# Stage ends by semaphores alone, and three output tiles of the third product begun together

## The edit

All eight blocks are opened with `no_gpsimd_drain=True`, and the barrier after the clearing of the semaphores is by semaphores only. In the third product output tiles 16, 17 and 18 are computed with contraction tiles 0 to 5 first, one output tile after the other, and then with contraction tiles 6 and 7. The high part of weight 18 is made between operand tile 6 and the move of tile 7 on ScalarE, its low part at the matching place on VectorE, and the low part of weight 17 before the last merge on GpSimd.

```diff
@@ clear_sems
     nc.clear_and_free_semaphores(OPEN[first:])
-    nc.all_engine_barrier()
+    nc.all_engine_barrier(sem_only=True)
@@ norm_mix, project, ssd_states, ssd outputs, mlstm states, mlstm outputs, out_proj, ffn (as in the first)
-        block = ctx.enter_context(nc.Block())
+        block = ctx.enter_context(nc.Block(no_gpsimd_drain=True))
@@ out_proj, gpsimd
-                if i % 2 == 1 and i + 2 < NT3 and i != 2 * KD - 1:
+                if i % 2 == 1 and i + 2 < NT3:
                     low(pool, i + 2)
...
-                if i == 2 * KD - 1:
-                    low(pool, i + 2)
@@ out_proj, scalar
             for i in range(NT3):
-                if i + 2 < NT3:
+                if i + 2 < NT3 and i != 2 * KD:
                     weight(i + 2)
...
                 if i == 2 * KD - 1:
                     operand_step(2, KD - 2)
+                    weight(i + 3)
                     moved_first(KD - 1)
                     operand_step(2, KD - 1)
@@ out_proj, tensor
-            for i in range(NT3):
-                gi = i // KD
+            def ready(i):
                 pe.wait_ge(w_hi, i + 1)
                 low_done(pe, i)
                 if i >= 4:
                     pe.wait_ge(out_done, i - 3)
-                for kt in range(KD):
-                    if i % KD == 0:
-                        pe.wait_ge(a_lo, i + kt + 1)
-                    for n, (w, x) in enumerate(((wh, ah), (wh, al), (wl, ah))):
-                        m = pe.matmul(acc[:, i % 4, 0:M], w[:, i % WS, kt, :], x[:, gi % 2, kt, :],
-                                      start=(kt == 0 and n == 0), stop=(kt == KD - 1 and n == 2))
-                m.then_inc(tile_done, 1)
+
+            def product(i, kt):
+                gi = i // KD
+                if i % KD == 0:
+                    pe.wait_ge(a_lo, i + kt + 1)
+                for n, (w, x) in enumerate(((wh, ah), (wh, al), (wl, ah))):
+                    m = pe.matmul(acc[:, i % 4, 0:M], w[:, i % WS, kt, :], x[:, gi % 2, kt, :],
+                                  start=(kt == 0 and n == 0), stop=(kt == KD - 1 and n == 2))
+                if kt == KD - 1:
+                    m.then_inc(tile_done, 1)
+
+            TOGETHER = range(2 * KD, 2 * KD + WS)
+            LATE = KD - 2
+            for i in range(NT3):
+                if i not in TOGETHER:
+                    ready(i)
+                    for kt in range(KD):
+                        product(i, kt)
+                elif i == TOGETHER[0]:
+                    for j in TOGETHER:
+                        ready(j)
+                        for kt in range(LATE):
+                            product(j, kt)
+                    for j in TOGETHER:
+                        for kt in range(LATE, KD):
+                            product(j, kt)
                 if i == 3:
@@ out_proj, vector
                 if i == 2 * KD:
                     operand_step(2, KD - 2)
+                    low(dve, i + 2)
                     moved(KD - 1)
                     operand_step(2, KD - 1)
-                if i % 2 == 0 and i + 2 < NT3:
+                elif i % 2 == 0 and i + 2 < NT3:
                     low(dve, i + 2)
```

## The program it belongs to

```python
def mixer(u, lp, ...):
    proj = u @ lp['w_in']                 # z, xbc, dt, q, k, v, o, i, f, gates
    ...                                   # conv, SSD scan (two directions), mLSTM (two directions)
    y_ssd = y @ lp['w_o_ssd']
    y_ml = hm @ lp['w_o_ml']
    out = (jax.nn.sigmoid(g_ssd) * y_ssd + jax.nn.sigmoid(g_ml) * y_ml) @ lp['w_out']
    return out, new_states

def trunk_layer(h, mod, lp, states, on_grid):
    shift1, scale1, gate1, shift2, scale2, gate2 = jnp.split(mod, 6, axis=-1)
    u = rmsnorm(h, lp['norm_mix']) * (1.0 + scale1) + shift1
    mix, new_states = mixer(u, lp, ...)
    h = h + gate1 * mix
    u = rmsnorm(h, lp['norm_ffn']) * (1.0 + scale2) + shift2
    h = h + gate2 * conv_ffn(u, lp, on_grid)
    return h, new_states
```

## Baseline

| | before |
|---|---|
| median of 3 runs | 1051.63 us (1050.75 to 1057.47) |
| the profiled execution's own time | 1054.45 us |
| its span (slowest core, core 2) | 1052.7 us |
| spans of the 8 cores | 1040.8 to 1052.7 us |
| mean granted TensorE clock by core | 0.911 to 0.922 |
| TensorE matmul busy | 904.3 us, 86% |
| VectorE busy | 555.5 us, 53% |
| ScalarE busy | 431.6 us, 41% |
| GpSimd busy | 163.2 us, 15% |
| the output stage's matmuls (3 rows of 192) | 59.4, 57.2 and 57.1 us |

### One profiled run, no edit

The page is one execution under the profiler, slowest core; times in us unless marked ns, Lnnn a source line. Parts: engine busy times, 40 slices in busy tenths (PEclk is TensorE's granted clock), DMA queues, the critical chain, the costliest instruction groups (busy, mean ns, idle before and its releaser), DMA issues. The chain is left out here.

```text
span 1052.7 us, 14611 instructions; the slowest of 8 cores (1040.8 to 1052.7 us)
## 1 busy us (share of the span) xinstructions
PE 904.3 (86%) x5612; PEld 795.6 (76%) x5612; DVE 555.5 (53%) x951; ACT 431.6 (41%) x847; POOL 163.2 (15%) x192
## 2 busy tenths in 40 slices
PE   4599999989989999999865687786498878999996
PEld 1378999969979999788643576676498876988884
DVE  2534367663233344110034674457758569999984
ACT  4353322231136544120118042534554466565652
POOL 0300000000001311101151202000435301111110
PEclk9799999989989999999978686769699889999997
DMA  8733455454464767314155173550254335656620
GB/s 266 246 120 109 142 165 166 147 183 158 164 205 123 216 216 222 127 40 125 50 154 187 54 222 107 167 186 1 102 191 146 128 140 182 218 201 211 209 82 24
DMA packets 65782, 160.63 MB, mean 153 GB/s; under 512 B 6512, under 2 KB 31264, under 8 KB 64816
## 3 DMA queue, kind: packets, MB, share of 16 engines
q1 hardware_dynamic: 59728, 138.73, 42.0%
q0 software_dynamic: 5984, 20.96, 5.1%
HBM read 139.32 MB, written 20.35 MB: 152 GB/s over the span
## 5 line engine op out<-in xcount | busy, mean ns | idle before, releaser
L277 PE MATMUL acc<-uh,wh 128*128 128x274 f32 (+3 forms) x616 | 165.0, 322 | 2.1 <-issue 2.1
L1009 DVE TENSOR_TENSOR wl<-raw,wh 128x1024 fp32r<-128x1024 f32 x58 | 70.9, 1225 | 181.4 <-ACT wh L893 181.2
L277 PE MATMUL acc<-uh,wl 128*128 128x274 f32 (+3 forms) x616 | 162.8, 319 | 0.0
L277 PE MATMUL acc<-ul,wh 128*128 128x274 f32 (+3 forms) x616 | 162.7, 319 | 0.0
L277 PEld LDWEIGHTS acc<-uh,wh 128*128 128x128 f32 x616 | 114.9, 191 | 16.7 <-issue 16.5
L277 PEld LDWEIGHTS acc<-ul,wh 128*128 128x128 f32 x616 | 115.9, 191 | 0.0
L277 PEld LDWEIGHTS acc<-uh,wl 128*128 128x128 f32 x616 | 115.6, 191 | 0.0
L893 ACT ACTIVATE wh<-raw 128x1024 fp32r<-128x1024 f32 x58 | 61.4, 1061 | 106.0 <-DMA raw<-in_w_in_ch 98.1
L2648 PE MATMUL acc_o<-a_hi,wh_o 128*128 128x274 f32 x192 | 59.4, 309 | 13.1 <-DVE a_lo L2674 11.0
L3027 DVE SCALAR_TENSOR_TENSOR y<-gp,par,y 128x128 f32<-128x128 f32 (+1 forms) x176 | 64.9, 368 | 7.2 <-ACT gp L2939 1.7
L2844 PE MATMUL uacc<-u,wh_u 128*128 128x274 f32 x176 | 52.5, 298 | 6.1 <-DVE u L3015 5.1
(11 more groups left out here) (412 smaller groups left out, 1911.8 us busy)
## 6 DMA issues: line engine op xcount, KB each, us to landing
raw<-in_w_in_ch SPq DMA_DIRECT2D x53, 512.0 KB, 5.7
raw_u<-in_w_up SPq DMA_DIRECT2D x44, 512.0 KB, 4.5
raw<-in_w_ada SPq DMA_DIRECT2D x38, 512.0 KB, 6.1
raw<-in_w_o SPq DMA_DIRECT2D x24, 512.0 KB, 3.9
raw_d<-in_w_down SPq DMA_DIRECT2D x22, 512.0 KB, 3.7
scr_xbc<-branch POOLq DMA_DIRECT2D x10, 576.0 KB, 8.3
raw<-scr_xbc SPq DMA_DIRECT2D x9, 640.0 KB, 7.4
wa<-in_w_ada SPq DMA_DIRECT2D x10, 512.0 KB, 11.0
```

What stands on the lines that cost most here:

```text
L277: ins = pe.matmul(acc[:, bank, 0:n], w, act[:, kt, t0:t0 + n], start=(kt == 0 and s), stop=(last_k and e))
L1009: dve.tensor_tensor(lo, w, hi.bitcast(F32), ALU.subtract).then_inc(lo_done, 1)
```

## Measured

New time over old: 0.9902, so faster.

| | before | after |
|---|---|---|
| median of 7 runs each | 1053.69 us | 1045.65 us |
| ratio | 1 | 0.9902 (95% interval 0.9874 to 0.9930) |
| the profiled execution's own time | 1054.45 us | 1044.99 us |
| its span, slowest core | 1052.7 us | 1043.2 us |
| TensorE matmul busy, slowest core | 904.3 us | 900.5 us |

A forecast was written before the change was run, and what follows sets the result against it. Stages were taken as bounded by TensorE while streaming and by chains of short steps at handovers. Savings of 5 us (projection's end) plus 4.2 us (third product), 9.2 us, turn 1051.6 into 1042.4 us, range 1036 to 1049.

The forecast's parts named there:

- The two terms of the forecast: Projection stage's end, 5 us saved, and start of the third product, 4.2 us saved; together 9.2 us.
- 5 us forecast: Projection's end: of 8.2 us between last store's issue and restart, 5 us saved; other stage ends give about nothing.
- some 3 us would remain: Projection's end: two semaphore barriers at about 0.5 us each, with semaphore clearing between them, remain, some 3 us.
- the drain of the store and the second barrier: Projection's end: these were claimed to make up most of the 8.2 us between the last store's issue and restart.
- The comparison that led there: Another stage end, where GpSimd has no store in flight, passes in 0.44 us, against 8.2 us at the projection's end.
- 4.2 us forecast: Third product's start: tile 19 starts near 825.7 in place of 829.9, 4.2 us saved, all on the path.
- the 54 matmuls that the forecast counted for this: Third product, new order: 54 matmuls, about 6.9 us at 0.13, fill the wait for tiles 6 and 7.
- The wait for tile 5 stays (1.6 us).: Third product: TensorE's wait for the low part of operand tile 5 remains at 1.6 us.
- The lower clock: Third product after the waits, until 825.8: 0.23 us from matmul to matmul against 0.13, costing another 2.7 us.
- The wait of 1.3 us forecast ahead of tile 18: Third product: tile 18 waits about 1.3 us for its weights, converted after the operand step of tile 6.
- The forecast's 14.6 us: Third product, tile 16 to tile 19: the prediction states only tile 19's start, near 825.7 in place of 829.9.
- the way to the slow side: New stalls keep clock low through tiles 16 to 19; undrained store delays loads: about 1054.5 us; slower by over 1%: 0.03.

## Review

### Why the total came out as forecast, and both terms did not

The kernel takes 0.9902 of its time (0.9874 to 0.9930), about 10 us less; 9.2 us less was forecast, and the median of 1045.65 us lies in the forecast range. The main cause is the drain of GpSimd at the end of the projection stage: TensorE's idle time there fell from 9.2 to 2.4 us on all eight cores, and with the new stage ends alone it is 2.4 us too. The new order of the third product gives the smaller part, 1.5 us as the mean of the cores. The two terms of the forecast were off in opposite directions, the first 1.8 us too small and the second 2.7 us too large as a mean, so that their sum came out near the measured one is luck.

**The stage end: 5 us forecast, 6.8 measured.** The place was right: only the projection's end gains, the others stay as they were, within 0.1 us or their spread from core to core. The mis-sized step was that some 3 us would remain between the last store's issue and the restart, for two semaphore barriers and the clearing between them, out of 8.2 us. No row of the kernel before showed these 3 us; 1.4 us remain.

**What the drain waits for: misread.** The forecast put the cost down to "the drain of the store and the second barrier". It is a drain, but not of the store, and the second barrier has next to no part in it. The second barrier, made semaphore-only by itself, gave 0.1 us. The drain stands in the trace of the kernel before as one instruction of GpSimd of 6.92 us, and 6.5 us of it come after the issue of the last store is over. The store lands 2.3 us after its issue, and a wait for that landing, added to the changed kernel, made the idle time 4.6 to 5.0 us; the same wait added to the kernel before made it 11.2 us, with a drain of 6.52 us. So with the last store landed the drain still costs 6.2 to 6.6 us. The Trainium skill, "DMA: Bandwidth & Descriptors", section "Anatomy of one DMA — SWDGE (gpsimd) path", gives a fit for one transfer issued by GpSimd of 2.0 us plus its bytes over 436e3 per us. For these 256 KB that would be 2.6 us by its figures, an estimate beside the measured 2.3, and it bears out as well that the transfer is not where 6.8 us go.

**The comparison that led there.** Another stage end, that of the output stage, passes in 0.44 us with the drain in place, and the forecast explained that by there being no store in flight. The trace of the kernel before shows two other reasons. GpSimd came to that end early: its drain there was over 11 us before ScalarE ended the stage, as its 11.8 us of idle time tell too. And that drain was short: it ended 0.3 us after GpSimd's own last pass, and at the other six stage ends the drain ended within 0.1 us of what GpSimd did last. At the projection's end GpSimd comes last, 0.3 us after ScalarE's last copy, and its drain is long, so 6.5 us of it are on the path.

Why it is long only there is not shown. GpSimd issued 79 transfers in the projection's block, 3 in the output stage's and none in the other six. Spread over them, 6.5 and 0.3 us are both about 0.1 us for each, an estimate from these two lengths. That the drain grows with the number of transfers issued would fit this, but no run changed that number.

**The third product: 4.2 us forecast, 2.2 us on most cores, a loss on some.** The mechanism was right: the three output tiles fill the waits for contraction tiles 6 and 7, both gone from the trace. Of the 54 matmuls that the forecast counted for this, 15 run ahead of the wait for tile 5, as they did before, and 39 fill the two waits, which is still enough. Two steps of the sum failed.

- "The wait for tile 5 stays (1.6 us)." It is 3.6 us. The change moved GpSimd's pass over weight 17 ahead of the last merge, and there it runs together with VectorE's move of tile 5, which takes 3.45 us in place of 1.48 us. In the kernel before, the same pass stretched the move of tile 6 in the same way. With the pass put back behind the merge and all else of the change kept, the wait is 1.64 us again and the stretched move is tile 6's. This is what the Trainium skill, "SBUF — State Buffer", section "Who interferes with whom", states: a VectorE instruction with two inputs in SBUF contends with a GpSimd instruction that reads SBUF, and contention on the ports that the two engines share is an exclusive lock. The trace agrees: the stretched pair ends 0.3 us after GpSimd's pass does, and the excess of 2.0 us is most of that pass's 2.5. GpSimd's merges contend as well: the pair takes 1.48 us beside one and 1.00 us with GpSimd idle. Putting the pass back is still no gain, since a wait of 2.5 us for weight 17 comes up and the stage takes 3.4 us more.
- The lower clock was taken out of the sum whole (2.7 us). It comes back after the wait of 3.6 us: in the change, the 57 matmuls between that wait and the one ahead of tile 19 take 9.0 us, where 57 at 0.127 us are 7.2. The granted clock (third figure from the end) was 0.66 over the 5 us behind the wait, so in part at the lower of its two levels, 1.2 GHz, and 1.00 over the next 4 us:

```profile
809.00:814.00 5.00, 4.92 (x26) 4.92 (x27) 3.88 (x7) 1.88 (x4) 0.61 (x1) 0.66 0.49 181
814.00:818.00 4.00, 4.00 (x33) 3.87 (x31) 1.58 (x7) 1.77 (x4) 0.20 (x1) 1.00 0.75 262
```

The wait of 1.3 us forecast ahead of tile 18 did not appear: the low part of its weight was done at 813.14 and TensorE came to it at 813.37. Together this gives the 16.9 us from tile 16 to tile 19: 72 matmuls at 0.127 us are 9.1, the two waits 3.6 and 2.2, the clock 1.8. On such cores it was 19.2 to 19.3 us before. The forecast's 14.6 us were worked out on the slowest core of before, where it was 18.8, and that core is of a second kind.

**Cores of two kinds.** The stage's first output tile takes 5.3 to 5.6 us on some cores, with a mean granted clock of 0.50 to 0.54, and 4.7 to 4.8 us on others, with 0.61 to 0.63: the clock rises earlier there. On the first kind the output stage goes from 93.8 to 94.2 us down to 91.4 to 92.0 us, the 2.2 us named. On the second it goes up, from 92.8 or 92.9 us to 93.5: the wait of 2.2 us ahead of tile 19 is followed by a lower granted clock there, and tile 19 takes 4.9 us, not 3.4. Here are the windows of tile 19, first on the one core of the second kind, then on one of the first (the number before DMA share and GB/s is the granted clock):

```profile
808.00:812.90 4.90, 4.90 (x27) 4.86 (x27) 1.69 (x5) 0.44 (x2) 3.14 (x1) 0.65 0.64 207
```

```profile
817.30:820.70 3.40, 3.40 (x27) 3.36 (x27) 1.71 (x5) 0.45 (x3) 3.16 (x1) 1.00 0.74 245
```

In the profiled executions three cores of before and one of after were of the second kind, and three of the new order alone. There the stage's mean was 92.4 us against 93.5 before, so the order is worth 1.1 to 1.5 us as a mean. What decides a core's kind was not tried. The forecast named stalls that keep the clock low as the way to the slow side; that came true on these cores only, at 0.7 us and not 7. The forecast's figure for that side, 1054.5 us, does not follow from its words either: "about 7 us more than is won" on top of 1051.6 would be 1058.6, and about 1054.5 comes out only when the 4.2 us won are taken off again.

**What stays open.** The idle time (6.8 us) and the output stage (1.5 us) make up 8.3 of the 9.1 us by which the traces differ. The rest lies in the stretches ahead of and behind them, which differ by more than that between executions of the same code. Between the 9.1 us that the two traces differ by and the 10 us of the ratio lies less than the ratio's interval, and the timed runs of either part alone scattered too much to share it out more finely. Nor is it known what the drain does in its 6.5 us; GpSimd's next two drains, within a microsecond behind it, took 0.16 and under 0.05 us.

### What to carry to other kernels

At a stage end, ask which engine arrives last. A drain is free on an engine that has been idle for longer than it takes, and is on the path of the one that comes last. Its length differs from end to end (under 0.1 us behind GpSimd's own work at six, 0.3 at one and 6.5 at one), so read it in the sequencer's rows of the block, and not off whether a store is in flight. When work is moved to fill a wait on one engine, list what now runs side by side on VectorE and GpSimd, since a pass of 2.5 us that changes places takes its contention along. And a wait that is shortened but not removed can keep its price in clock.

### What the runs showed of the hardware

- GpSimd's drain at the end of a block in which it issued 79 transfers: 6.92 us, 6.5 of them after the issue of the last store was over, and 6.52 us with that store landed. TensorE's idle time there was 9.2 us with the drain and 2.4 without, and with the store landed 11.2 and 4.6 to 5.0.
- At the seven other stage ends the drain ended within 0.05 to 0.3 us of GpSimd's own last work. In the barrier less than a microsecond behind the long drain it took under 0.05 us.
- A VectorE pair of 128x256 with two SBUF inputs: 1.00 us with GpSimd idle, 1.48 us beside GpSimd's merge (1.14 us for two additions), 3.44 to 3.51 us when a GpSimd pass of 128x1024 starts within it. In the last case the pair ends 0.3 us after the pass.
- The same program falls into two patterns of the clock from core to core in one execution, and a change to the waits can win on one (2.2 us) and lose on the other (0.7 us).
